# RMSNorm of a decoder trunk: from tile by tile to phase by phase

### What is the reference?

```python
def rms_norm(x, g):
    y = x * lax.rsqrt(jnp.mean(x * x, axis=-1, keepdims=True) + EPS)
    return y * g

for l in range(4):
    # even layer: norm, input projection, pooling mixer and mLSTM, output projection
    # odd layer: norm, projection, gelu, layer norm, spatial gating, output projection
    x = mixer(x, rms_norm(x, g_mix[l]))
    # FFN: norm, gate and up projection, conv of width 3, gelu, down projection
    x = conv_ffn(x, rms_norm(x, g_ffn[l]))
y = rms_norm(x, g_final)
```

### What was edited?

`rmsnorm` runs each step for all five tiles before the next step begins, with one scratch tile SQ of [128, 8, 2112] bf16 (33,792 bytes a partition) and one RS of [128, 2112] f32 (8,448 bytes) in place of two SQ of 8,192 and two RS of 2,048 bytes. `final` calls it with a function that gives the destination and, after each tile's multiplies, transposes and stores the tile; YF and YT are taken from the arena ahead of SQ and RS.

```diff
-        def rmsnorm(gcol, H):
-            SQ = [AR.alloc("SQ%d" % i, [128, 8, 512], BF16) for i in range(2)]
-            RS = [AR.alloc("RS%d" % i, [128, 512], F32) for i in range(2)]
+        def rmsnorm(gcol, H, out_fn=None):
+            SQ = AR.alloc("SQ", [128, 8, NT_], BF16)
+            RS = AR.alloc("RS", [128, NT_], F32)
+            pss = []
             for ti, (t0, tn) in enumerate(TT):
-                sq = SQ[ti % 2]
-                rs = RS[ti % 2]
-                act(sq[:, :, 0:tn], X[:, :, t0:t0 + tn], AF.Square)
+                act(SQ[:, :, t0:t0 + tn], X[:, :, t0:t0 + tn], AF.Square)
+            for ti, (t0, tn) in enumerate(TT):
                 ps = nps()
-                mmg(ps[:, 0:tn], [(onesB, sq[:, dc, 0:tn]) for dc in range(8)])
-                act(rs[:, 0:tn], ps[:, 0:tn], AF.Sqrt, bias=EPS, scale=1.0 / 1024)
-                S.op("dve", lambda e, rs=rs, tn=tn: e.reciprocal(out=rs[:, 0:tn], in_=rs[:, 0:tn]), reads=[rs[:, 0:tn]], writes=[rs[:, 0:tn]])
+                pss.append(ps)
+                mmg(ps[:, 0:tn], [(onesB, SQ[:, dc, t0:t0 + tn]) for dc in range(8)])
+            for ti, (t0, tn) in enumerate(TT):
+                act(RS[:, t0:t0 + tn], pss[ti][:, 0:tn], AF.Sqrt, bias=EPS, scale=1.0 / 1024)
+            for ti, (t0, tn) in enumerate(TT):
+                S.op("dve", lambda e, t0=t0, tn=tn: e.reciprocal(out=RS[:, t0:t0 + tn], in_=RS[:, t0:t0 + tn]), reads=[RS[:, t0:t0 + tn]], writes=[RS[:, t0:t0 + tn]])
+            for ti, (t0, tn) in enumerate(TT):
                 for dc in range(8):
-                    stt(H[:, dc, t0:t0 + tn], X[:, dc, t0:t0 + tn], gcol[:, dc:dc + 1], rs[:, 0:tn], ALU.mult, ALU.mult)
-            AR.release("SQ0", "SQ1", "RS0", "RS1")
+                    dst = H[:, dc, t0:t0 + tn] if out_fn is None else out_fn(ti, dc, tn)
+                    stt(dst, X[:, dc, t0:t0 + tn], gcol[:, dc:dc + 1], RS[:, t0:t0 + tn], ALU.mult, ALU.mult)
+                if out_fn is not None:
+                    out_fn(ti, None, tn)
+            AR.release("SQ", "RS")
...
         def final():
...
+            rmsnorm(gfin, None, out_fn=out_fn)
+            AR.release("YF0", "YF1", "YT0", "YT1")
```

More of the change, by code:

```diff
@@ L1222, in final, with out_fn @@
         def final():
-            SQ = [AR.alloc("SQ%d" % i, [128, 8, 512], BF16) for i in range(2)]
-            RS = [AR.alloc("RS%d" % i, [128, 512], F32) for i in range(2)]
             YF = [AR.alloc("YF%d" % i, [128, 8, 512], F32) for i in range(2)]
             YT = [AR.alloc("YT%d" % i, [128, 1024], F32) for i in range(2)]
[L1227 to L1230, removed]
+            kk = [0]
+            def out_fn(ti, dc, tn):
                 yf = YF[ti % 2]
[L1232 to L1238, removed]
+                if dc is not None:
+                    return yf[:, dc, 0:tn]
+                t0 = TT[ti][0]
                 for c0 in range(0, tn, 128):
                     cn = min(128, tn - c0)
-                    yt = YT[k % 2]
-                    k += 1
+                    yt = YT[kk[0] % 2]
+                    kk[0] += 1
                     for half in range(2):
@@ L1250, in final @@
                         S.dma("sp", st, D["ys"], yt[0:cn, :])
-            AR.release("SQ0", "SQ1", "RS0", "RS1", "YF0", "YF1", "YT0", "YT1")
+            rmsnorm(gfin, None, out_fn=out_fn)
+            AR.release("YF0", "YF1", "YT0", "YT1")
         def dump_x():
```

### Where does the old version spend its time?

How to read it: one execution, slowest core, us unless ns; L and a number is a source line. 1 busy time by engine, 2 the same in 40 slices (tenths; PEclk the granted TensorE clock), 3 DMA queues, 4 the chain that set the end, 5 groups by cost and what they waited for, 6 DMA issues and landing times.

```text
span 4462.3 us, 62645 instructions; the slowest of 8 cores (4423.8 to 4462.3 us)
## 1 busy us (share of the span) xinstructions
PE 3384.5 (76%) x20012; PEld 1708.1 (38%) x20012; DVE 2472.3 (55%) x4528; ACT 1096.3 (25%) x2437; POOL 877.3 (20%) x1378
## 2 busy tenths in 40 slices
PE   2557868998867678899865687788886766888883
PEld 1226733444323234344322674344442333343432
DVE  0544565555573655555664356656556365555564
ACT  0313431111124421111131243211112542111112
POOL 0132211111113401111113221111111340221210
PEclk8678978899869789988877898899997988999986
DMA  5113321111131101111111332121113110111111
GB/s 73 23 27 49 60 43 29 29 29 29 15 56 20 25 10 29 29 29 29 15 19 27 49 59 43 20 38 29 29 15 56 19 25 10 29 29 29 29 18 78
DMA packets 214971, 144.95 MB, mean 32 GB/s; under 512 B 96302, under 2 KB 195046, under 8 KB 214372
## 3 DMA queue, kind: packets, MB, share of 16 engines
q0 software_dynamic: 114656, 96.77, 15.6%
q1 hardware_dynamic: 100004, 44.17, 4.1%
HBM read 217.67 MB, written 20.73 MB: 53 GB/s over the span
## 4 chain that ended last, share of the span: by engine, by line
PE 43%; DVE 22%; POOL 10%; ACT 9%; issue 9%; DMA 4%; SPq 1%; DVEq 1%; ACTq 0%; POOLq 0%
PE ps L900 41%; DVE arena L882 15%; ACT arena L867 8%; POOL arena L878 5%; POOL arena L871 4%; DMA arena<-w_in_even 3%; DVE arena L871 2%; DVE arena L1011 2%; PE ps L920 2%; SPq L207 1%; ACT L867 1%; POOL arena L889 1%; PE ps L912 1%; DMA arena<-xp 1%; DVEq L173 1%
## 5 line engine op out<-in xcount | busy, mean ns | idle before, releaser
L900 PE MATMUL ps<-arena 128*128 128x512 bf16 (+4 forms) x18680 | 3238.0, 335 | 700.0 <-ACT arena L867 282.2
L900 PEld LDWEIGHTS ps<-arena 128*128 128x128 bf16 x18680 | 1585.0, 102 | 2321.9 <-issue 1303.7
L871 DVE TENSOR_TENSOR arena<-arena,ps 128x512 f32<-128x512 f32 (+3 forms) x1640 | 951.0, 593 | 648.6 <-PE ps L900 334.3
L882 DVE SCALAR_TENSOR_TENSOR arena<-arena 128x512 f32<-128x512 f32 (+5 forms) x1392 | 854.7, 635 | 546.6 <-POOL arena L878 382.9
L867 ACT ACTIVATE arena<-ps 128x128 bf16<-128x128 f32 (+7 forms) x1427 | 516.3, 396 | 1480.0 <-PE ps L900 1199.5
L867 ACT ACTIVATE arena<-arena 128x512 f32<-128x512 f32 (+9 forms) x719 | 482.3, 671 | 1537.5 <-DVE arena L882 1159.8
L889 POOL COPY arena<-arena 128x32 f32<-128x32 f32 (+2 forms) x542 | 110.2, 204 | 1829.4 <-ACT arena L867 1753.2
L871 POOL TENSOR_TENSOR arena<-arena 128x1024 bf16<-128x1024 f32 (+7 forms) x105 | 318.4, 3033 | 311.2 <-ACT arena L867 254.1
L878 POOL TENSOR_SCALAR arena<-arena 128x512 f32<-128x512 f32 (+1 forms) x440 | 304.9, 693 | 227.5 <-ACT arena L867 227.1
L920 PE MATMUL ps<-arena 128*128 128x128 f32 (+7 forms) x728 | 119.7, 321 | 186.7 <-DMA arena<-xp 88.3
L912 PE MATMUL ps<-arena 128*128 128x128 bf16 (+5 forms) x604 | 100.8, 253 | 186.5 <-POOL arena L871 120.0
(11 more groups left out here) (38 smaller groups left out, 390.2 us busy)
## 6 DMA issues: line engine op xcount, KB each, us to landing
arena<-w_ffn_gate POOLq DMA_DIRECT2D x20, 1024.0 KB, 11.8
arena<-w_ffn_up POOLq DMA_DIRECT2D x20, 1024.0 KB, 18.4
arena<-w_ffn_down POOLq DMA_DIRECT2D x20, 1024.0 KB, 21.9
arena<-xp SPq DMA_DIRECT2D x16, 512.0 KB
arena<-sc SPq DMA_DIRECT2D x32, 256.0 KB
arena<-w_in_even POOLq DMA_DIRECT2D x32, 256.0 KB, 4.6
oc_s<-arena SPq DMA_DIRECT2D x32, 256.0 KB
arena<-w_in_odd POOLq DMA_DIRECT2D x8, 1024.0 KB, 19.4
```

The source lines that it names most:

```text
L871: S.op(eng, lambda e: e.tensor_tensor(out=out, in0=in0, in1=in1, op=op), reads=[in0, in1], writes=[out])
L882: S.op("dve", lambda e: e.scalar_tensor_tensor(out=out, in0=in0, scalar=sc, in1=in1, op0=op0, op1=op1), reads=aps(in0, sc, in1), writes=[out])
L900: inst = e.matmul(out, lhsT=l, rhs=r, start=(i == 0), stop=(i == n - 1))
```

### How fast was the old version?

| what | value |
|---|---|
| time, median of 2 runs | 4583.78 us (4496.29 to 4671.27) |
| the profiled execution, its own time | 4463.84 us |
| its span, the slowest core | 4462.3 us (cores 4423.8 to 4462.3) |
| granted TensorE clock of that core, share of full speed | 0.855 |
| busy PE / DVE / ACT / POOL | 76% / 55% / 25% / 20% |
| chain that ended last: PE / DVE / POOL / ACT / issue / DMA | 43% / 22% / 10% / 9% / 9% / 4% |
| reciprocals of the layer norms (L1011) | 40, busy 111.5 us |
| multiply groups of the final norm begin at | 4362.98, 4386.98, 4414.06, 4438.13, 4454.91 us |

### What was expected?

The norm's chain over ScalarE, TensorE and VectorE, with loads queued behind it, was taken as the bound. 66 + 60 + 12 - 22 = 116 us on an undisturbed 4480 gave 4595 us, 4530 to 4685 holding it 8 times in 10.

### Did it help?

The edit cost 2.8% of the run time.

| | before | after |
|---|---|---|
| time, median | 4503.38 us (10 runs) | 4686.31 us (11 runs) |
| ratio, 95% interval | | 1.0275 [1.0169, 1.0381] |
| profiled execution, its own time | 4463.84 us | 4576.94 us |
| span of the slowest core | 4462.3 us | 4575.4 us |
| spans of the eight cores | 4423.8 to 4462.3 | 4555.1 to 4575.4 |

The kernel became slower. The medians hold runs in which the cores of a die ran at a lower clock, so the ratio, which leaves these runs out, and the profiled executions are what is compared here. The interval's lower end lies under 2%: that the loss is over 2% is likely, and not beyond doubt, by these runs.

A forecast was written before the change was run, and what follows sets the result against it.

The forecast's parts named there:

- Later by the wait for five Squares: Each layer norm: all sums wait for five Squares, first reciprocal near 19.7 us, not 8.1; norm some 12 us later.
- The order on VectorE: Layer norms: all reciprocals precede the first multiply, five multiply groups (23 us) follow; VectorE ends near 57 us, against 45.6.
- FFNs: Four FFNs: conv state load overlaps RS and waits for the last multiply, transposes behind it; 16.5 us later each, 66 us.
- Odd layers: Two odd layers: `b_spatial` waits for the norm, the weights behind it; TensorE starts some 30 us later each, 60 us.
- Even layers: Two even layers: the weight load comes free earlier and hides part of the norm's delay; 6 us each, 12 us.
- The final norm: Final norm: a tile takes 12.6 us instead of 24; against the later first tile a net gain of 22 us.
- The strongest rival: Later loads hide in existing waits, only VectorE's 12 us count, partly covered; about 4520 us; within 2% given 0.31.

### Why was the prediction right, and where it was off?

**The outcome.** Forecast: 116 us more, 1.026 times, slower by over 2% with a chance of 0.66. Measured: 1.0275 [1.0169, 1.0381], and 131 us more on the fastest core (4423.8 to 4555.1 us). The forecast time of 4595 us, with 4530 to 4685 around it, added the 116 us to a base of 4480, for which it gave no row; the profiled executions took 4463.84 and 4576.94 us. The median of all runs after, 4686.31 us, lies just above that range; it holds the runs at the lower clock. The main cause has two parts. Each of the eight layer norms ends 10 us later on VectorE, or a little more, since its first reciprocal begins 19.8 us after the first Square where it had begun at 8.1: eight times the 10.2 us of the first FFN are 82 us, and the even layers pass on 5 us more each. And the larger scratch covers places of the arena that later loads go to, so that they start only when the norm is over: 52 us. With only the 8 KB tile of reciprocals moved out of the way, the fastest core took 4503.5 in place of 4555.1 us. With the large scratch alone, in a kernel whose norms still go tile by tile, it took 4478.2 in place of 4423.8. The final norm gives 11 us back.

**Luck in the sum.** By the terms below, 13 us too much for the FFNs and the odd layers stand against 18.5 too little for the even layers and 11 too much gain for the final norm. So 116 came nearer to 131 than its parts did.

**Later by the wait for five Squares: right, 12 us forecast, 10.2 measured.** The forecast took from the scheduler, which counts a strided access as one span of bytes, that every sum would wait for all five Squares, and put the first reciprocal at 19.7 us; it came at 19.8. With five SQ tiles in place of the large one it came at 15.2. The forecast overcounted a little on VectorE: 14 + 23 us against 36.1 measured (the same work took 37.5 us tile by tile).

**The order on VectorE: the forecast counted it without asking which half of it cost.** With VectorE put back to tile by tile and the Squares left in front, the norm ended at 57.1 us and the time was 1.031; with the Squares put back among the sums and VectorE left by phases, it ended at 58.4 us. Either half of the new order costs all of it. Before, one Square, one group of sums and one Sqrt were enough for VectorE to begin, and its 8.8 us for a tile covered the 7.9 us in which ScalarE and TensorE made the next. By phases ScalarE's 15.5 us of Squares lie bare in front of it.

**FFNs: right, 66 us forecast, 61 measured** (16.9 + 13.1 + 15.7 + 11.0 by the stages, and 4 by which the last of them looks shorter because the final norm's first Square, where it ends, comes sooner; with the final norm alone changed the last FFN took 634.6 us in place of 638.6). The forecast had each FFN 16.5 us later, 12 of them by the norm and the rest by the load of the conv state. Of 15.6 us at the start of the first FFN, 10.2 are the norm's end and 5.4 the conv state: it was asked for when the last multiply was done, and its transposes ran 3.7 us later. The Trainium skill, "DMA: Bandwidth & Descriptors", in its rules for kernel authors, says to issue a DMA early and wait on its semaphore late, so that the fixed cost is overlapped. The trace agrees: issued 14 us ahead of the first Square the same load cost nothing, and behind the norm it cost 5.4 us in the first FFN.

**Odd layers: right in mechanism, 60 us forecast, 52 measured** (24.5 + 27.2). The forecast had `b_spatial`, the bias of the spatial gating, and behind it the weights in GpSimd's order, asked for only after the norm, 30 us a layer. They were. From the issue of `b_spatial` to that of the weights took 7.6 us and not 11.2, because `b_spatial` landed in 5.1 us (7.7 before) and GpSimd's copies behind it took 2.1 us in place of 3.3. The first weight was used 11.4 us after its issue; the estimate was 10.

**Even layers: wrong, 12 us forecast, 30.5 measured (15.1 + 15.4).** The step that failed is "the weight load comes free earlier and hides part". It did come free earlier, at 140.20 us in place of 154.05, and TensorE's first matmuls of the layer began at the same time as before (159.24 against 158.89 us). But what the layer waits for next is VectorE: the clearing of a PSUM tile and the gate scans stand behind the last multiply in its order. Timeline of the first even layer before the change, first Square at 120.30:

```profile
154.05 1.97 POOL L207 DMA_DIRECT2D arena<-w_in_even  x2 [149.11 <-PE ps L900]
...
158.89 6.04 PE L900 MATMUL ps<-arena 128*4 128x512 bf16 x16 [5.46 <-DMA arena<-w_in_even]
...
166.08 0.48 DVE L892 MEMSET ps<- 128x512 f32 x1
```

And after it, first Square at 120.41:

```profile
140.20 1.98 POOL L207 DMA_DIRECT2D arena<-w_in_even  x2 [135.28 <-PE ps L900]
...
159.24 6.18 PE L900 MATMUL ps<-arena 128*4 128x512 bf16 x16 [13.69 <-DVE arena L882]
...
176.56 0.48 DVE L892 MEMSET ps<- 128x512 f32 x1
...
181.22 1.41 PE L920 MATMUL ps<-arena 4*128 4x4 f32 x12 [9.39 <-DVE arena L889]
...
191.94 4.13 POOL L871 TENSOR_TENSOR arena<-arena 128x2366 f32<-128x2366 f32 x1 [41.19 <-ACT arena L867]
```

The clearing was 10.5 us earlier before, and GpSimd's first pooling sum, at 179.28, 12.7 earlier. The further 2.2 us come from TensorE. The group of 32 gate matmuls ahead of that sum, before and after (stretch, its length, busy time of PE, PEld, DVE, ACT and POOL, granted clock, DMA share, GB/s):

```profile
172.70:178.58 5.88, 5.88 (x34) 2.18 (x32) 0.00 (x0) 1.40 (x3) 0.00 (x0) 1.00 0.00 0
182.56:191.24 8.68, 8.68 (x33) 2.72 (x32) 0.00 (x0) 1.40 (x3) 0.00 (x0) 0.67 0.00 0
```

After the change TensorE had been idle for 9.4 us, waiting for VectorE's gate scans, and the group, at a granted clock of 0.67 over its stretch, so in part at the lower level of 1.2 GHz, took 2.8 us longer than at the full 2.4. The last 2.4 us of the 15.1 come further on and stay open. That earlier weights are worth nothing here shows in the kernel with the large scratch alone: its first matmuls of this layer came 32.0 us after the first Square in place of 38.6, the clearing at 45.5 us as before (45.8), and the layer took 509.4 us in place of 506.7. When VectorE began tile by tile behind the early Squares, the first matmuls came 29.3 us after the first Square in place of 38.8, and the layer was no shorter either (522.0 us). The Trainium skill, "PSUM — Partial Sum Buffer", section "Engine vs sequencer instructions", calls the queues of ScalarE, VectorE and GpSimd strict FIFO; the trace agrees, the clearing needs nothing from the norm and starts at 176.56 us, right behind the multiplies.

**The final norm: mis-sized, 22 us forecast, 11 measured.** With the final norm alone changed, the last FFN and it took 740.1 us against 750.8. The term was a tile at 12.6 us in place of 24. The first took 12.5 and the fourth 12.7, but the second 15.6 and the third 20.5: 11 us too much, with three waits of 2.8, 3.8 and 3.7 us of VectorE and TensorE for stores that have nothing to do with them. The scheduler records a DMA by its slot and count, but a later wait for it asks for the slot's newest count:

```python
                _, si, val = ev
                val = self.slots[si].count
```

The sync engine's DMAs use 24 slots in turn. In the scheduler's lists for the changed kernel the transposes of the third tile wait on slots 15, 16 and 17, for DMAs that had brought the counts to 32; they wait for 144, which the eighth, ninth and tenth stores of the output bring. The old records cover the arena's first bytes, where YF lies since it is allocated ahead of the scratch. In the lists of the kernel before, the final norm's transposes have no such wait, but the Square of its third tile waits for the eighth store in the same way, and that tile took 27.1 us where its neighbours took 24. Every profile with the new final norm shows the two stalls of the transposes, 3.7 to 3.8 us each. This rests on the lists and the traces; a kernel with the wait for the old count was not tried.

**The strongest rival** was that the later loads hide in waits that exist anyway, near 4520 us. They do not: placement cost 54 us when added alone and gave 52 back when taken out alone.

### What carries over to other kernels?

Find the engine that sets the end of a chain and ask when it can begin: a loop over tiles that starts it after one tile of the engines ahead is worth more than grouping each engine's work, and here putting back one engine's order alone gained nothing. Before a scratch buffer grows, look at what is allocated in its place next: a load that went out under the computation may now wait for the last reader, and everything in the order of its queue with it. Where a scheduler works by bounding spans, or by recycled semaphores, a tile with strides or an old record is a wait that no data needs; one tile for each step is the cheap way round the first.

### What did the runs show of the hardware that was not expected?

- The sums run back to back reach the upper clock level inside the norm. Stretches of the changed kernel's first FFN norm (length, busy time of PE, PEld, DVE, ACT and POOL, then the granted clock, the DMA share and GB/s):

```profile
659.80:663.20 3.40, 3.40 (x9) 1.22 (x10) 0.00 (x0) 0.00 (x0) 0.00 (x0) 0.56 0.00 0
663.30:668.40 5.10, 5.10 (x32) 2.39 (x30) 4.45 (x2) 1.74 (x3) 0.08 (x1) 1.00 0.00 0
```

  The first group of eight ran at about half the clock (1.2 GHz), the rest at full (2.4 GHz); in the kernel before, where each group stood alone between waits of 4.3 us or more, all four full groups of that norm ran at 0.50 to 0.52 and took 3.5 to 3.6 us. With the Sqrts 1.7 us apart and a reciprocal at 3.35 us, it sped up nothing that counts.
- Equal VectorE work took 36.1 us in two long runs and 37.5 us in ten short ones: 1.4 us for eight changes fewer between reciprocals and multiplies, under 0.2 us each.
- The three copies on GpSimd ahead of the odd layer's weights took 3.34 us while VectorE's multiplies ran beside them, and 2.13 us with VectorE idle (after the change, and with the reciprocals' tile moved). The eight multiplies beside the slow copies took 6.66 us in place of 5.39. What the two engines share there was not tested.
